# An encoder trunk on eight cores: first weights of the merge stage loaded in the SSD stage, LayerNorm by pairs among the next 512 tokens' blocks, FFN in turns of 512 tokens by 1024 channels

## The edit

Three things. Merge's gate weights and the first quarter of its branch weights are loaded in the last group of the SSD stage, into that stage's Wu and dg buffers, and FFN's first two w1 blocks are loaded in merge; the other branch weights are still loaded when merge begins. The LayerNorm is split into steps for pairs of tiles (one trip to ScalarE for two tiles), applied in place; in merge and in FFN's last token turns these steps stand on every engine between the blocks of the next 512 tokens, and only the last 512 tokens' LayerNorm follows after the matmuls. In the first LayerNorm the pairs are staggered by one, with eight tile buffers for three. FFN goes in 16 turns, each 512 tokens by 1024 hidden channels, so that each output half is one sum of 8 matmuls instead of 4 (8 sums into acc per turn, 128 in all per layer instead of 256); acc is loaded behind the first turns, with the scaling folded into the first sum. Merge also doubles the y input buffer, runs the gate two blocks ahead, and stores of FFN's results are issued by SyncE.

```diff
+def ln_stats(K, dve, d, ph, t, src):
+    st = d.st[t // 2 % 2]
     dve.settle()
+    dve.step(dve.e.bn_stats(st[:, t % 2, 0:6], src[:, 0:512]))
+    dve.step(dve.e.bn_stats(st[:, t % 2, 6:12], src[:, 512:1024]))
+def ln_aggr(K, dve, d, ph, g):
+    lnv = K.ev("ln_var")
+    st, mv = d.st[g % 2], d.mv[g % 2]
     dve.settle()
+    for i in range(2):
+        dve.step(dve.e.bn_aggr(mv[:, 0:2, i], st[:, i, :].rearrange("p (t j) -> p t j", j=3)))
     dve.settle()
+    dve.e.tensor_scalar(out=mv[:, 1, :], in0=mv[:, 1, :], scalar1=LN_EPS, scalar2=None, op0=ALU.add).then_inc(lnv.sem, lnv.up((ph, g)))
...
+def ln_newton(K, dve, d, ph, g):
+    lnr = K.ev("ln_rs")
+    mv = d.mv[g % 2]
+    dve.wait_ge(lnr, (ph, g))
+    v, o, x = mv[:, 1, :], mv[:, 2, :], mv[:, 3, :]
     dve.step(dve.e.tensor_tensor(out=x, in0=v, in1=o, op=ALU.mult))
     dve.settle()
     dve.step(dve.e.tensor_tensor(out=x, in0=x, in1=o, op=ALU.mult))
     dve.step(dve.e.tensor_scalar(out=x, in0=x, scalar1=-0.5, scalar2=1.5, op0=ALU.mult, op1=ALU.add))
     dve.settle()
     dve.step(dve.e.tensor_tensor(out=o, in0=o, in1=x, op=ALU.mult))
+def ln_apply(K, dve, d, ph, t, src):
+    xn, gbd = K.ev("ln_x"), K.ev("ln_gb")
+    mv = d.mv[t // 2 % 2]
     dve.wait_ge(gbd, (ph, 1))
     dve.settle()
+    dve.step(dve.e.scalar_tensor_tensor(out=src, in0=src, scalar=mv[:, 0, t % 2:t % 2 + 1], in1=d.gb[:, 0, :], op0=ALU.subtract, op1=ALU.mult))
     dve.settle()
+    dve.e.scalar_tensor_tensor(out=src, in0=src, scalar=mv[:, 2, t % 2:t % 2 + 1], in1=d.gb[:, 1, :], op0=ALU.mult, op1=ALU.add).then_inc(
+        xn.sem, xn.up((ph, t)))
     dve.wait_ge(xn, (ph, t))
...
+def ln_quarter_dve(K, dve, d, ph, n, s, tile):
+    t, g = n * 4, n * 2
+    if s in (0, 1):
+        ln_stats(K, dve, d, ph, t + s, tile(t + s))
+    elif s == 2:
+        ln_aggr(K, dve, d, ph, g)
+    elif s in (3, 4):
+        ln_stats(K, dve, d, ph, t + s - 1, tile(t + s - 1))
+    elif s == 5:
+        ln_aggr(K, dve, d, ph, g + 1)
+        ln_newton(K, dve, d, ph, g)
+    elif s in (6, 7):
+        ln_apply(K, dve, d, ph, t + s - 6, tile(t + s - 6))
+    elif s == 8:
+        ln_newton(K, dve, d, ph, g + 1)
+    elif s in (9, 10):
+        ln_apply(K, dve, d, ph, t + s - 7, tile(t + s - 7))
+def ln_quarter_act(K, act, d, ph, n, s, tile, turn):
+    t, g = n * 4, n * 2
+    if s == 3:
+        ln_act_rs(K, act, d, ph, g)
+    elif s == 6:
+        ln_act_rs(K, act, d, ph, g + 1)
+    elif s in (7, 8) and turn:
+        ln_act_hb(K, act, d, ph, t + s - 7, tile(t + s - 7))
+    elif s == 10 and turn:
+        ln_act_hT(K, act, d, ph, t, K.hT)
+        ln_act_hb(K, act, d, ph, t + 2, tile(t + 2))
+    elif s == 11 and turn:
+        ln_act_hT(K, act, d, ph, t + 1, K.hT)
+        ln_act_hb(K, act, d, ph, t + 3, tile(t + 3))
+    elif s in (13, 14) and turn:
+        ln_act_hT(K, act, d, ph, t + s - 11, K.hT)
+def ln_quarter_pe(K, pe, d, ph, n, s):
+    t = n * 4
+    if s in (9, 10):
+        ln_pe(K, pe, d, ph, t + s - 9, K.identb)
+    elif s in (12, 13):
+        ln_pe(K, pe, d, ph, t + s - 10, K.identb)
...
+            for g in range(9):
+                if g < 8:
+                    for t in (2 * g, 2 * g + 1):
+                        dve.wait_ge(xind[t % 4], (ph, t))
+                        ln_stats(K, dve, d, ph, t, tile(t))
+                    ln_aggr(K, dve, d, ph, g)
+                if g > 0:
+                    ln_newton(K, dve, d, ph, g - 1)
+                    ln_apply(K, dve, d, ph, 2 * g - 2, tile(2 * g - 2))
+                    ln_apply(K, dve, d, ph, 2 * g - 1, tile(2 * g - 1))
         def act_prog(act):
+            for g in range(10):
+                if g < 8:
+                    ln_act_rs(K, act, d, ph, g)
+                if g >= 2:
+                    ln_act_hT(K, act, d, ph, 2 * g - 4, K.hT)
+                    ln_act_hT(K, act, d, ph, 2 * g - 3, K.hT)
+                if 1 <= g < 9:
+                    ln_act_hb(K, act, d, ph, 2 * g - 2, tile(2 * g - 2))
+                    ln_act_hb(K, act, d, ph, 2 * g - 1, tile(2 * g - 1))
...
+def ssd_weights(s, wssd, c):
+    if c > 0:
+        return wssd[c - 1][:]
+    return s.dg[:].rearrange("p a b c -> p (a b c)")[:, 0:4096].rearrange("p (k n) -> p k n", k=16)
+def load_ssd_weights(K, pool, l, c, dst):
+    d = K.ev("w_ssd%d" % c)
+    pool.e.dma_start(out=dst, in_=K.din["w_ssd"][l].rearrange("p (k n) -> p k n", k=16)[:, :, c * 256:(c + 1) * 256]).then_inc(
+        d.sem, d.up(l, 16))
+def load_merge_first(K, pool, l, s, cv_ps):
+    pool.wait_ge(cv_ps, (l, 7, 3, 3))
+    for i in range(2):
+        d = K.ev("w_gs%d" % i)
+        pool.e.dma_start(out=s.Wu[i][:], in_=K.din["w_gate"][l, 1].rearrange("p (k n) -> p k n", k=8)[:, :, i * 512:(i + 1) * 512]).then_inc(
+            d.sem, d.up(l, 16))
+    load_ssd_weights(K, pool, l, 0, ssd_weights(s, None, 0))
...
+def merge_phase(K, l, s, w1):
...
+            def y_in(n):
+                if n >= 2:
+                    sp.wait_ge(br_ps, (l, n - 2, 7))
+                for j in range(2):
+                    e = yT_d[n % 2][j]
+                    sp.e.dma_start(out=yTb[n % 2][:, 8 * j:8 * j + 8, :],
+                                   in_=K.yTd[8 * j:8 * j + 8, :, n * 512:(n + 1) * 512].rearrange("k p t -> p k t")).then_inc(e.sem, e.up((l, n), 16))
...
+            for k in range(32):
+                n, c = k // 8, k % 8
+                if n > 0:
+                    ln_quarter_pe(K, pe, d, ph, n - 1, 2 * c)
+                    ln_quarter_pe(K, pe, d, ph, n - 1, 2 * c + 1)
+                branch_block(k)
+                if k + 2 < 32:
+                    gate_block(k + 2)
+                if c == 7:
+                    pe.wait_ge(mT_sb, (l, n, 7))
+                    pe.wait_ge(wo_d, l)
+                    for t in range(n * 4, n * 4 + 4):
+                        out_tile(n, t)
+            for i in range(15):
+                ln_quarter_pe(K, pe, d, ph, 3, i)
...
+            for k in range(32):
+                n, c = k // 8, k % 8
+                dve.wait_ge(gate, at(k))
+                dve.wait_ge(br_ps, at(k))
+                if k >= 2:
+                    dve.wait_ge(mT_sb, at(k - 2))
+                dve.e.tensor_tensor(out=tmpf[k % 2][:], in0=psY[k % 2][:], in1=gsg[k % 3][:], op=ALU.mult).then_inc(
+                    gated.sem, gated.up(at(k)))
+                if n > 0:
+                    ln_quarter_dve(K, dve, d, ph, n - 1, 2 * c, tile)
+                    ln_quarter_dve(K, dve, d, ph, n - 1, 2 * c + 1, tile)
+                if c == 7:
+                    for t in range(n * 4, n * 4 + 4):
+                        residual(t)
+                        if n == 3 and t == 13:
+                            dve.wait_ge(res, (l, 13, 1))
+                            for i in range(3):
+                                ln_quarter_dve(K, dve, d, ph, 3, i, tile)
+                    dve.wait_ge(res, (l, n * 4 + 3, 1))
+            for i in range(3, 11):
+                ln_quarter_dve(K, dve, d, ph, 3, i, tile)
...
+            load_ff(K, pool, l, "w_ff1", w1, 0)
+            load_ff(K, pool, l, "w_ff1", w1, 1)
...
+def ffn_phase(K, l, last, w1):
...
+            for n in range(4):
+                if n > 0:
+                    sp.wait_ge(f1_ps, (l, n - 1, 7))
+                for t in range(4 * n, 4 * n + 4):
+                    sp.e.dma_start(out=acc[:, t, :], in_=K.hres[t * 128:(t + 1) * 128, :]).then_inc(acc_d[n].sem, acc_d[n].up((l, t), 16))
             for t in range(NT):
+                sp.wait_ge(xn, (ph, t))
+                sp.e.dma_start(out=(K.y if last else K.hres)[t * 128:(t + 1) * 128, :], in_=acc[:, t, :]).then_inc(
+                    hso[t % 4].sem, hso[t % 4].up((ph, t), 16))
...
+            def hidden(i, j):
+                fb, n = i // 4 * 2 + j // 4, i % 4
+                pe.wait_ge(w1_d[fb % 4], (l, fb))
+                if i * 8 + j >= 2:
+                    pe.wait_ge(f1_r, back(i, j, 2))
+                for kc in range(8):
+                    ins = pe.e.matmul(psH[j % 2][:], lhsT=w1[fb % 4][:, kc, j % 4 * 128:j % 4 * 128 + 128],
+                                      rhs=K.hT[:, kc, n * 512:(n + 1) * 512], start=kc == 0, stop=kc == 7)
+                ins.then_inc(f1_ps.sem, f1_ps.up((l, i, j)))
+            def output(i, o):
+                half = o % 2
+                if i * 8 + o >= 4:
+                    pe.wait_ge(f2_acc, back(i, o, 4))
+                pe.wait_ge(f1_d, (l, i, 6))
+                pe.wait_ge(f1_p, (l, i, 7))
+                for j in range(8):
+                    fb = i // 4 * 2 + j // 4
+                    pe.wait_ge(w2_d[fb % 4], (l, fb))
+                    ins = pe.e.matmul(psO[o % 4][:], lhsT=u[i % 2][:, j, o // 2 * 128:o // 2 * 128 + 128], rhs=w2[fb % 4][:, j % 4, half * 512:(half + 1) * 512],
+                                      start=j == 0, stop=j == 7)
+                ins.then_inc(f2_ps.sem, f2_ps.up((l, i, o)))
+            for j in range(8):
+                hidden(0, j)
```

(202 more changed lines are left out.)

357 lines of the change are left out of this document (104 added, 253 removed).

## What the kernel has to compute

```python
def layer_norm(x, g, b):
    mu = jnp.mean(x, axis=-1, keepdims=True)
    var = jnp.mean(jnp.square(x - mu), axis=-1, keepdims=True)
    return (x - mu) * lax.rsqrt(var + LN_EPS) * g + b

# end of hybrid_mixer (the "merge" stage): y is the SSD output, 2048 channels, ya the attention branch
ys = y @ w_ssd_br                                   # 2048 -> 1024
gates = jax.nn.sigmoid(u @ w_gate + b_gate)         # two gates of 1024 channels
merged = gates[:, :, 0] * ya + gates[:, :, 1] * ys
mix = merged @ w_o                                  # 1024 -> 1024

def reference(x, ...):
    h = layer_norm(x, ln0_g, ln0_b)
    for l in range(2):
        h = layer_norm(DN_ALPHA * h + mixer(h), ln1_g[l], ln1_b[l])
        h = layer_norm(DN_ALPHA * h + jnp.square(jax.nn.relu(h @ w_ff1[l])) @ w_ff2[l], ln2_g[l], ln2_b[l])
    return h                                        # w_ff1: 1024 -> 4096, w_ff2: 4096 -> 1024
```

## Baseline

| | |
|---|---|
| time before, median of 3 (lowest to highest) | 4961.21 us (4939.07 to 5443.97) |
| the profiled execution | time 4943.42 us, span 4941.7 us, mean granted TensorE clock 0.914 |
| busy share of the span | TensorE 80%, VectorE 47%, ScalarE 38%, GpSimd 17% |
| FFN of the last layer, from its first load to the end | 4347.4 to 4941.7 us |
| FFN matmuls, both layers (L1699, L1715) | 4096 of 128x512 |
| merge matmuls of one quarter | 8 x 24 + 64 of 128x512 |
| first and last start of the merge branch matmuls (L1563), both layers | 1599.9 and 4295.8 us |
| last LayerNorm transpose of merge, second layer (L303) | 4341.2 us |
| VectorE: sum into acc, 128x512 (L1778) | 687 ns |
| VectorE: square, 128x512 (L1766) | 693 ns |
| VectorE: the LayerNorm's statistics of 512 columns (L255, L256) | 695 and 676 ns |

### Profiler output for the unedited kernel

One profiled execution on the slowest core, in us unless ns is written; L12 is line 12 of the kernel. 1 busy time (PEld: TensorE's weight loads), 2 busy tenths in 40 slices (PEclk: granted clock), 3 DMA queues, 4 the chain that ended last, 5 costly groups with the idle time before them and its releaser, 6 DMA issues. The chain is left out here.

```text
span 4941.7 us, 82305 instructions; the slowest of 8 cores (4916.2 to 4941.7 us)
## 1 busy us (share of the span) xinstructions
PE 3975.9 (80%) x26876; PEld 2104.8 (43%) x27272; DVE 2319.6 (47%) x5238; ACT 1866.8 (38%) x3535; POOL 829.3 (17%) x1182
## 2 busy tenths in 40 slices
PE   1899779999985765899759996999999857749993
PEld 1565445555542332344326644455555423324441
DVE  6454225555553242345656622455555523315557
ACT  3354236566663121311225522566565512231110
POOL 0000022232221111111100001322322211111110
PEclk9998899999996987899879997999999878979995
DMA  5541131111103533311124203111210063241111
GB/s 145 89 74 25 37 61 32 30 32 30 32 16 74 109 98 97 87 35 35 39 74 92 52 26 61 25 32 30 44 35 18 14 117 117 69 136 35 35 26 68
DMA packets 241643, 282.07 MB, mean 57 GB/s; under 512 B 77648, under 2 KB 205552, under 8 KB 236368
## 3 DMA queue, kind: packets, MB, share of 16 engines
q0 software_dynamic: 85184, 159.07, 16.5%
q1 hardware_dynamic: 156048, 117.72, 8.7%
HBM read 310.76 MB, written 70.25 MB: 77 GB/s over the span
## 5 line engine op out<-in xcount | busy, mean ns | idle before, releaser
L1715 PE MATMUL p_fpsO<-s_w,s_ffu 128*128 128x512 bf16 x2006 | 485.2, 402 | 61.2 <-DVE s_acc L1778 58.2
L1699 PE MATMUL p_psH<-s_hT,s_w 128*128 128x512 bf16 x2006 | 449.1, 383 | 100.2 <-ACT s_rl L1741 58.8
L1013 PE MATMUL p_bkA<-s_hT,s_Wu 128*128 128x512 bf16 x2028 | 483.8, 382 | 38.2 <-DMA s_Wu<-w_g 36.9
L1429 POOL TENSOR_TENSOR s_xd<-s_xs,s_dtdec 128x256 bf16<-128x256 bf16 x480 | 303.0, 654 | 1152.5 <-PE p_bkZ L1104 684.8
L1778 DVE TENSOR_TENSOR s_acc<-s_acc,p_fpsO 128x512 f32<-128x512 f32 x512 | 348.9, 687 | 100.7 <-PE p_fpsO L1715 95.0
L1741 ACT ACTIVATE s_rl<-p_psH 128x512 f32<-128x512 f32 x256 | 152.6, 597 | 621.5 <-PE p_psH L1699 621.5
L1563 PE MATMUL p_mpsY<-s_yTb,s_wssd 128*128 128x512 bf16 x1000 | 249.1, 402 | 149.2 <-DMA s_wgs<-w_gate 79.0
L1699 PEld LDWEIGHTS p_psH<-s_hT,s_w 128*128 128x128 bf16 x2048 | 202.1, 99 | 344.8 <-issue 108.4
L1715 PEld LDWEIGHTS p_fpsO<-s_w,s_ffu 128*128 128x128 bf16 x2048 | 207.6, 102 | 327.6 <-issue 109.6
L1181 ACT ACTIVATE s_ME<-p_bkS 128x512 bf16<-128x512 f32 x512 | 287.4, 601 | 56.9 <-PE p_bkS L1090 53.6
L1013 PEld LDWEIGHTS p_bkA<-s_hT,s_Wu 128*128 128x128 bf16 x2048 | 182.6, 98 | 277.2 <-issue 92.3
(11 more groups left out here) (197 smaller groups left out, 6835.4 us busy)
## 6 DMA issues: line engine op xcount, KB each, us to landing
s_w<-w_ff POOLq DMA_DIRECT2D x32, 1024.0 KB, 12.5
hres<-s_ln_xn POOLq DMA_DIRECT2D x48, 512.0 KB, 5.7
s_rowR<-rows SPq DMA_DIRECT2D x1024, 1.5 KB
s_Wu<-w_g POOLq DMA_DIRECT2D x16, 1024.0 KB, 9.3
yTd<-s_yst SPq DMA_DIRECT2D x128, 128.0 KB, 1.9
s_yTb<-yTd SPq DMA_DIRECT2D x8, 2048.0 KB, 12.6
s_hin<-hres SPq DMA_DIRECT2D x32, 512.0 KB, 4.7
s_acc<-hres SPq DMA_DIRECT2D x32, 512.0 KB, 5.5
```

What stands on the lines that cost most here:

```text
L1013: ins = pe.e.matmul(b[:], lhsT=Wu[g % 2][:, kc, k * 128:(k + 1) * 128], rhs=K.hT[:, kc, n * 512:(n + 1) * 512], start=kc == 0, stop=kc == 7)
L1429: pool.e.tensor_tensor(out=xd[i % 3][:, d_, :].rearrange("p (r d) -> p r d", r=4), in0=xs[g % 2][:, c, :].rearrange("p (r d) -> p r d", r= ...
L1699: ins = pe.e.matmul(psH[j % 2][:], lhsT=w1[fb % 2][:, kc, fc * 128:(fc + 1) * 128], rhs=K.hT[:, kc, n * 512:(n + 1) * 512], start=kc == 0, ...
L1715: ins = pe.e.matmul(psO[o % 4][:], lhsT=u[fb % 2][:, fc, t * 128:(t + 1) * 128], rhs=w2[fb % 2][:, fc, half * 512:(half + 1) * 512], start ...
```

## A guess before measuring

TensorE was taken as mostly not the limit where the change acts, except in FFN's main part. Savings of 208 us in FFN, 144 in merge and 25 in the first LayerNorm, about 375 off near 4942, gave 4570 us, range 4500 to 4670.

## On the chip

New time over old: 0.9456, so faster.

| | before | changed |
|---|---|---|
| lowest of all executions | 4939.00 us | 4675.71 us |
| ratio, 95% interval | | 0.9456 (0.9413 to 0.9500) |

The changed kernel is faster by 5.4%, 263 us by the lowest times. The forecast was 4570 us, 370 saved, range 4500 to 4670.

The account below looks back on a forecast made before the run.

Parts of the forecast that it names:

- 45 us of a window: FFN's start before the change: TensorE waits 45 us while acc is loaded and scaled.
- FFN, forecast 208 us: FFN stage: 490 us per layer against 594, 104 saved per layer, 208 for both.
- The main term: FFN, per layer: 2048 matmuls at 0.22 us make 445 us.
- what the LayerNorm steps in the turns would cost: FFN turns with LayerNorm steps: 8 us of stalls per layer, VectorE about 28 us against 28 us of matmuls.
- the last turn's stalls: FFN's last turn: 11 us more of stalls per layer.
- the tail behind the last matmul: FFN's end: a tail of about 22 us for four tiles, per layer.
- Merge, forecast 144 us: Merge stage: 296 us per layer against about 368, 72 saved per layer, 144 for both.
- the term for stalls and quarter joints: Merge, per layer: 18 us for stalls and the joints between quarters.
- the last quarter's LayerNorm: End of merge, per layer: 28 us for the last quarter's LayerNorm.
- The start of merge, forecast 20 us per layer: Merge, per layer: 20 us for start and later weights; not all of the 33 us weight wait is won.
- The first LayerNorm, forecast -25 us: First LayerNorm: staggered pairs cut about 7.3 us a tile to 5.5 to 6, 25 us saved.
- The strongest way to end slower: LayerNorm's steps hold up TensorE each turn and drop its clock throughout: 560 us cost, about 5130 us; slower, chance 0.01.

## Review

### Why the prediction was right on the side and wrong on the size

The main cause of the measured 263 us is FFN. Two things left its critical path in each layer. At its start TensorE had waited about 20 us for the first w1 block and then about 29 for a ReLU that stood behind ScalarE's scaling of acc; now acc comes behind the first turns, and the first w1 blocks are already there. (The prediction put both waits, 45 us of a window, down to acc alone.) At its end 16 whole LayerNorms of about 8 us each had spread the last 118 matmuls over 132 us; now twelve of the sixteen tiles are normalised beside matmuls, and 35 us follow the last matmul. With the new FFN alone, first LayerNorm and merge untouched, the kernel took 4759.6 us against 4933.6 (174 less); it then still waited 18.9 and 17.9 us in its two layers for the w1 load that the full change makes in merge. In the full change FFN's two stretches are 203 us shorter.

**FFN, forecast 208 us, measured 203: right in the sum, not in each layer.** The sum was 490 us for a layer; the last layer's took 491. The main term was right (2048 matmuls at 0.216 us are 442, put at 445), and so was what the LayerNorm steps in the turns would cost: nearly nothing at the end (TensorE 37 of 40 us busy at full clock), although VectorE was 33 us busy in the same stretch. That the total came within 1 us is partly luck: the last turn's stalls were 2.9 us where 11 had been put, and the tail behind the last matmul 35 where 22 had been put. The first layer gave 93 us instead of 104. Only there does FFN transpose tiles among its blocks, and the ten waits for the cast ahead of the last four tiles add up to 25 us: the same fault as in merge, and smaller, since in two of the three turns a wait is 2.8 us at most and leaves the clock nearly alone; in the third one is 8.7.

**Merge, forecast 144 us: wrong, measured 57.** The failing step is the term for stalls and quarter joints, 18 us per layer. From the first output projection of a layer to the first of its last quarter the changed kernel took 230 us in either layer; 768 matmuls at 0.216 us are 166 and twelve tiles' transposes about 6, so the term was about 58 us. The cause was not VectorE's load, which is the same with the transposes moved. It was the place of one group of instructions in TensorE's order: each tile's LayerNorm transposes stood ahead of the block's matmuls, and ScalarE's cast of that tile came 0.8 to 3.8 us later. For the first tile the cast waits for VectorE's apply; for the others it stands in ScalarE's order behind the sigmoid of the gate that TensorE had just finished. TensorE therefore waited four times a quarter, 33 us in the twelve waits of the first layer, and after a wait ran 16 matmuls in 4.6 to 6.2 us instead of 3.6, at a granted clock of 0.79 over 1680 to 1720 us. With nothing changed but the transposes moved behind the same block's matmuls the kernel took 4573.5 us, 102 less, a quarter 59.0 us instead of 78.1, the stretch of 230 us took 177, and the granted clock was 1.00 in both of the windows 1640 to 1720 and 1720 to 1800 us. So of the 58 us some 33 were waits, about 20 slower matmuls, and 5 what remains with the transposes moved. This term alone, 40 us a layer over its 18, is more than the 6 us by which the time lies outside the range. That the kernel with the transposes moved lands on the forecast 4570 is luck: there the stalls (5 us a layer) are below their term, and the start of merge and the first LayerNorm are still above theirs. So is the last quarter's LayerNorm below its own: 28 us had been put behind the last 64 matmuls of merge, and about 20 passed in the changed kernel.

The spacing tells the two levels of TensorE's clock apart: behind the wait the weight loads of consecutive matmuls follow each other every 0.43 us (1690.24, 1690.67, 1691.10), otherwise 16 matmuls pass in 3.45 us, 0.216 each. The two are the levels of 1.2 and 2.4 GHz. The Trainium skill, "TensorE: Matmul & The Clock Gate", section "Wait — 56ns, not 53.3ns?", states 426.7 ns cold and 215.7 ns warm from start to start for 512 columns; the trace agrees.

**The start of merge, forecast 20 us per layer beside its matmuls: wrong by a smaller amount.** From the end of SSD to the first output projection 79 us passed in the first layer and 73 in the second (88 before, in the first), of which 41.5 are its 192 matmuls: about 37 and 31 us. The first weights did come early, and the 33 us wait in front of them vanished; but the other branch weights, the output weights, FFN's first w1 blocks, the residual and now two quarters of y are all requested within about 20 us and share the transfer engines (DMA share 1.1 for 60 us), so the branch weights landed 46 us after their request, no sooner than before (44). With the second quarter's y held back they landed after 38 us, TensorE's wait for them fell from 15.3 to 3.8 us, and the projection started 11 us earlier. The Trainium skill, "DMA: Bandwidth & Descriptors", section "Issuing engines are not separate DMA queues", says that transfers started by different engines run on the same 16 DMA engines and interleave; here y is issued by SyncE and the weights by GpSimd, and the shorter wait agrees. In the whole the mending is worth about 11 us by the means of the cores' merge stretches, though the slowest core of the one execution showed only 4 (4671.6 us). What FFN's w1 blocks cost the branch weights no run shows.

**The first LayerNorm, forecast -25 us: wrong, +6.5.** The step that failed was that VectorE sets its pace. Before the change it was 73% busy; after it only 49%, in 50 to 75 us, since a load of x then waited for the store of the tile four before it, although the buffer that it takes is that of the tile eight before: four semaphores for eight buffers. SyncE's queue waited 82 us for those stores. With eight semaphores VectorE was 88% busy in the same window, the first projection started at 107.9 us instead of 138.3 and the kernel took 4645.5 us, 30 less: the forecast gain (24 us against the 131.8 before) was there, behind a wait in the change that the prediction did not follow.

**The strongest way to end slower** that the prediction named was that FFN's LayerNorm steps, in order between other work, hold TensorE up in each turn and drop its clock throughout, for 560 us. In kind it came true, in another stage and at a fifth of the price: in merge it cost 52 and 55 us in the two layers, the difference that moving the transposes made there. In FFN it is seen in the first layer only, as 25 us of waits.

### What to carry to other kernels

When work of one tile is threaded between the blocks of another, follow each engine's order by itself: the consumer's slot must lie behind the producer's slot plus its time. A slot that was one block early cost its wait here, and then up to 2.6 us more in the 16 matmuls behind it, at the lower clock. Cheap to try: the same instructions one position later gave 102 us. For a ring of buffers check that the wait in front of a refill names the tile that held the buffer, and count the semaphores as well as the buffers. A weight loaded ahead only helps as far as the transfers that follow it can keep up.

### What the runs showed of the hardware

Short pauses were enough to bring the clock down. Pauses of 2.9 and 1.3 us with eight transposes between them were followed by 16 matmuls in 6.10 us, a single one of 3.7 us by 16 in 6.18 us, while the pauses of about 1 us at the joints of quarters were followed by full speed (3.61 us for 16), and so was one of 1.4 us ahead of a tile's transposes in the run with the transposes moved (3.62 us for 16). The matmuls behind such a pause cost up to 2.6 us more than the pause itself.

The two cores of a pair (0 and 1, 2 and 3, and so on) differ by 12 to 34 us, mostly by 20 to 30 (4650.5 and 4679.0 us in one pair of the changed kernel), and which of them is the longer changes between executions. A stage should be compared on the longer cores of both kernels, or up to 30 us may be read into the change; or on the mean of many cores, which showed 11 us where the slowest core showed 4.
